# Two layers of mixing and feed-forward: normalizations by halves, four projection pieces in plain f32 between score groups, and another order of the compressed branch

### Which function is being tuned?

```python
for l in range(2):
    h = rmsnorm(x, attn_norm[l])
    (q, kc, vc, ksl, vsl, kwn, vwn, gts, gq, gk, gv, ga, gr, uv) = split_columns(h @ w_in[l])
    o_nsa = nsa_mixer(...)        # gates * (compressed + selected + window attention), 8 heads of 64
    o_gla = gla_mixer(...)        # 4 heads; attn_ij = q_i k_j exp(b_i - b_j), then rmsnorm(o) * silu(r)
    o_sg = spatial_gating(uv, ...)# gelu, layernorm of v, triangular 128x128 matmul, times u
    x = x + concatenate([o_nsa, o_gla, o_sg]) @ w_out[l]
    h = rmsnorm(x, ffn_norm[l])
    x = x + (silu(h @ w_gate[l]) * (h @ w_up[l])) @ w_down[l]
x = rmsnorm(x, final_norm)
# second block: x += mixed attention @ w_out; x += hier_moe(rmsnorm(x)); rmsnorm(x)

def rmsnorm(x, g):
    return x * rsqrt(mean(x * x, -1) + 1e-6) * g
```

### What was edited?

- The last four projection pieces before the attention (`Q1`, `SLC`, `WIN`, `CMP`) are no longer split: TensorE multiplies the raw f32 weights with the f32 activations, 16 matmuls of 256 columns in place of 48 in fp32r. Their 128x2048 rounding on ScalarE and remainder on VectorE fall away; ScalarE copies their results out of PSUM in place of VectorE.
- These pieces stand between the five groups of GLA scores, and the scores now always use banks 0 to 3. The GLA output matmul comes after the transposes of the rotated queries and keys.
- Each normalization squares the residual by halves of 512 columns as its additions end; the second root takes the first half's sum as its bias, the tiles are scaled and transposed one by one, and the table of ScalarE is asked for with a dummy instruction ahead. The last down piece and the last output piece signal single banks.
- In the feed-forward input, ScalarE applies the gain and rounds straight from PSUM, and VectorE forms the remainder from PSUM.
- The compressed scores come ahead of the fourth unit's values, and output piece 1 after the compressed values.

```diff
+UNSPLIT = (P_Q1, P_SLC, P_WIN, P_CMP)
+SPLIT1 = PIECES1 - len(UNSPLIT)
...
-        qr = xT[:, 0:4, :].rearrange("p c t -> p (c t)").rearrange("p (t n) -> p t n", t=TT)
-        kr = xT[:, 4:6, :].rearrange("p c t -> p (c t)").rearrange("p (t k n) -> p t k n", t=TT, k=2)
+        qr = nat[:, :, 0:512]
...
+            def rows_unsplit(l, i, name):
+
+                s = i % SLOTS
+                out = wait_empty(pe, l, name)
+                pe.wait_ge(landed[s], 16 * (l * (PIECES1 // SLOTS) + i // SLOTS + 1))
+                for t in range(TT):
+                    for k in range(KC):
+                        ins = pe.matmul(out[:, t * CW:(t + 1) * CW], xT[:, k, t * P:(t + 1) * P],
+                                        raw[:, s, k * CW:(k + 1) * CW], start=k == 0, stop=k == KC - 1)
+                ins.then_inc(released, 1)
...
-                    for b in range(4):
+                    for b in (0, 2, 1, 3):
                         t, half = b // 2, b % 2
                         for c in range(2):
                             o = c * D + half * 512
@@ -704,26 +733,28 @@
                                         (a_hi[:, c, t * P:(t + 1) * P], a_lo[:, c, t * P:(t + 1) * P]),
                                         (w[0][:, o:o + 512], w[1][:, o:o + 512]),
                                         first and c == 0, last and c == 1)
+                        if last and b != 3:
+                            ins.then_inc(once("sum_bank_done"), 1)
...
-                for n in range(N_LEVEL + 1):
+                def level_scores(n):
...
-                rows_piece(l, P_Q1, "z6")
-                rows_piece(l, P_SLC, "z7")
+
+                level_scores(0)
+                rows_unsplit(l, P_Q1, "z6")
+                level_scores(1)
+                rows_unsplit(l, P_SLC, "z7")
+                level_scores(2)
...
-                rows_piece(l, P_WIN, "z8")
-
+                rows_unsplit(l, P_WIN, "z8")
+                level_scores(3)
+                rows_unsplit(l, P_CMP, "z9")
+                level_scores(4)
+
+                pe.wait_ge(once("rope_ready"), l + 1)
+                transposes(l, ["qT0", "qT1"], qr)
+                out = wait_empty(pe, l, "kT")
+                for k in range(2):
+                    for t in range(TT):
+                        zc = (Z_SLC, Z_WIN)[k]
+                        ins = pe.transpose(out[:, (k * TT + t) * P:(k * TT + t + 1) * P], z[:, t, zc:zc + P], ident)
+                fill(l, "kT", ins)
+                wait_emptied(pe, l, "z9")
+                transposes(l, ["cT"], z[:, :, Z_KC:Z_KC + 256])
                 pe.wait_ge(once("gla_scores_ready"), l + 1)
...
-                prob_transposes(l, 3, 4, Sb)
                 pe.wait_ge(once("kcn_ready"), l + 1)
                 out = wait_empty(pe, l, "kcT")
                 fill(l, "kcT", pe.matmul(out[:, 0:64], kcn[0:64, :], ident[0:64, 0:64], start=True, stop=True))
-                values(l, 3, units[3], pT, o, ["o1_0", "o1_1"], False)
+                prob_transposes(l, 3, 4, Sb)
...
-                out_piece(l, 1)
+                values(l, 3, units[3], pT, o, ["o1_0", "o1_1"], False)
...
+                out_piece(l, 1)
...
+            def take_z(l, i, name):
+                wait_piece(act, piece(l, i))
+                src = bank[use_of(l, name)[0]].rearrange("p (t c) -> p t c", t=TT)
+                empty(l, name, act.activation(z[:, :, i * CW:(i + 1) * CW], src, ACT.Copy))
+                wait_emptied(act, l, name)
+
+            def table(func):
+
+                act.activation(table_dummy, eps_t, func)
+
+            def norm(no, part):
+
+                table(ACT.Sqrt)
+                for h in range(2):
+                    for t in range(TT):
+                        part(h, t)
+                        cs = slice(h * 512, h * 512 + 512)
+                        act.activation(nat[:, t, cs], x[:, t, cs], ACT.Square,
+                                       accum_out=sumsq[:, 2 * h + t:2 * h + t + 1]).then_inc(squared, 1)
+                        if h:
+                            if t == 0:
+                                act.wait_ge(bias_ready, no + 1)
+                            act.wait_ge(squared, 4 * no + 3 + t)
+                            act.activation(rms[:, t:t + 1], sumsq[:, 2 + t:3 + t], ACT.Sqrt, bias=half_bias[:, t:t + 1],
+                                           scale=1.0 / D).then_inc(rms_ready, 1)
+
+            def added(l):
+
+                return lambda h, t: wait_emptied(act, l, f"acc{2 * t + h}")
...
+            def gain_hi(l):
+
+                gain = layer_const("ffn_g")
+                for g in range(4):
+                    src = wait_filled(act, l, f"fT{g}")
+                    for c in range(2):
+                        k = 2 * g + c
+                        ins = act.activation(xT_hi[:, k, :], src[:, c * SEQ:(c + 1) * SEQ], ACT.Identity,
+                                             scale=gain[:, k:k + 1])
+                    ins.then_inc(acts_hi, 1)
...
+            def norm_bias(no):
+
+                dve.wait_ge(squared, 4 * no + 2)
+                dve.tensor_scalar(half_bias, sumsq[:, 0:TT], 1.0 / D, EPS, ALU.mult, ALU.add).then_inc(bias_ready, 1)
+
+            def norm(no, scaled, gain=None):
+
                 for t in range(TT):
-                    ins = dve.tensor_scalar(nat[:, t, :], x[:, t, :], rstd[:, t:t + 1], None, ALU.mult)
-                    if t == 0:
-                        then(ins)
-                return ins
+                    dve.wait_ge(rms_ready, 2 * no + t + 1)
+                    then(dve.reciprocal(rstd[:, t:t + 1], rms[:, t:t + 1]))
+                    if gain is None:
+                        ins = dve.tensor_scalar(nat[:, t, :], x[:, t, :], rstd[:, t:t + 1], None, ALU.mult)
+                    else:
+                        ins = dve.scalar_tensor_tensor(nat[:, t, :], x[:, t, :], rstd[:, t:t + 1], gain, ALU.mult,
+                                                       ALU.mult)
+                    scaled(t, ins)
+
+            def inc_normed(t, ins):
+
+                ins.then_inc(normed, 1)
...
+            def gain_lo(l):
+
+                gain = layer_const("ffn_g")
+                for g in range(4):
+                    name = f"fT{g}"
+                    src = bank[use_of(l, name)[0]]
+                    dve.wait_ge(acts_hi, l * acts_per_layer + 8 + g + 1)
+                    for c in range(2):
+                        k = 2 * g + c
+                        ins = dve.scalar_tensor_tensor(xT_lo[:, k, :], src[:, c * SEQ:(c + 1) * SEQ], gain[:, k:k + 1],
+                                                       xT_hi[:, k, :].bitcast(F32), ALU.mult, ALU.subtract)
+                    empty(l, name, ins)
+                    wait_emptied(dve, l, name)
+                    dve.sem_inc(acts_ready, 1)
...
-                add_output(l, lambda: wait_piece(dve, l * PIECES1 + base + 3 * nunits - 1))
-
-            def add_output(l, done):
-
-                done()
-                for b in range(4):
+
+                def done(n):
+                    if n < 3:
+                        dve.wait_ge(once("sum_bank_done"), l * 3 + n + 1)
+                    else:
+                        wait_piece(dve, l * PIECES1 + base + 3 * nunits - 1)
+
+                add_output(l, done, l * 2 + 2)
+
+            def add_output(l, done, no):
+
+                for n, b in enumerate((0, 2, 1, 3)):
                     t, half = b // 2, b % 2
+                    done(n)
+                    if n == 3:
+                        norm_bias(no)
                     xs_ = x[:, t, half * 512:(half + 1) * 512]
                     empty(l, f"acc{b}", tt(xs_, bank[b][:, :], xs_, ALU.add))
                     wait_emptied(dve, l, f"acc{b}")
...
-                low(l, 6)
...
+                take_levels(0)
...
-                low(l, 8)
-                evac_z(l, 6, "z6")
+                take_levels(1)
...
-                low(l, 9)
-                evac_z(l, 7, "z7")
+                take_levels(2)
+
+                wait_emptied(dve, l, "z6")
+                (q1, q2), (x1, x2) = halves(qr, 8), halves(z[:, :, Z_Q:Z_Q + 512], 8)
+                c_, s_ = (bc(const(n).rearrange(rr, t=TT), 2, 8) for n in ("cos_q", "sin_q"))
+                a_, b_ = (v.rearrange("p (t h f) -> p t h f", t=TT, h=8) for v in (t1, t2))
+                tt(a_, x1, c_, ALU.mult)
+                then(tt(b_, x2, s_, ALU.mult))
+                then(tt(q1, a_, b_, ALU.subtract))
+                tt(a_, x2, c_, ALU.mult)
+                then(tt(b_, x1, s_, ALU.mult))
+                then(tt(q2, a_, b_, ALU.add))
+                take_levels(3)
...
+                gsrc = wait_filled(dve, l, "gla")
+                empty(l, "gla", dve.tensor_copy(go, gsrc[:, :]))
+                wait_emptied(dve, l, "gla")
+                wait_emptied(dve, l, "gla")
+                then(tt(t1, go, go, ALU.mult))
+                h8 = "p (n d) -> p n d"
```

(54 more changed lines are left out.)

238 lines of the change are left out of this document (98 added, 140 removed).

### What does the profiler show before the change?

How to read it: one execution, slowest core, us unless ns; L and a number is a source line. 1 busy time by engine, 2 the same in 40 slices (tenths; PEclk the granted TensorE clock), 3 DMA queues, 4 the chain that set the end, 5 groups by cost and what they waited for, 6 DMA issues and landing times.

```text
span 2008.8 us, 28684 instructions
## 1 busy us (share of the span) xinstructions
PE 1777.6 (88%) x10624; PEld 1580.8 (79%) x10624; DVE 1335.7 (66%) x1445; ACT 1051.0 (52%) x1025; POOL 0.2 (0%) x4
## 2 busy tenths in 40 slices
PE   4789799969788899959989889489999999999995
PEld 4778599969677799858888788468888888888884
DVE  3886544446874544445443446579999999999995
ACT  3445344435262433433332543268888888888883
POOL 0000000000000000000000000000000000000000
PEclk9888899988887899978987899689999999999998
DMA  5232155542231355534321043248898898888883
GB/s 214 86 125 105 43 187 184 182 175 85 92 119 42 128 187 188 188 112 147 126 86 64 19 168 126 100 163 329 333 341 327 334 342 327 334 340 328 334 341 109
DMA packets 53562, 379.77 MB, mean 189 GB/s; under 512 B 6081, under 2 KB 6257, under 8 KB 8177
## 3 DMA queue, kind: packets, MB, share of 16 engines
q1 hardware_dynamic: 52096, 374.78, 50.6%
q10 hardware_dynamic: 1392, 3.97, 0.6%
HBM read 377.68 MB, written 1.05 MB: 189 GB/s over the span
## 4 chain that ended last, share of the span: by engine, by line
PE 63%; DVE 5%; ACT 3%; issue 2%; DVEq 0%; ACTq 0%
PE banks L572 17%; PE banks L574 17%; PE banks L573 17%; PE banks L1060 3%; PE banks L678 2%; PE banks L652 2%; PE banks L1077 1%; PE banks L664 1%; ACT arena L1162 1%; PE banks L623 1%; DVE arena L1473 1%; ACT arena L1172 1%; ACT nat L1126 1%; DVE x L1473 1%; ACT w_hi L1115 0%
## 5 line engine op out<-in xcount | busy, mean ns | idle before, releaser
L1473 DVE TENSOR_TENSOR w_lo<-raw,w_hi 128x2048 fp32r<-128x2048 f32 x301 | 688.1, 2292 | 252.8 <-ACT w_hi L1115 215.6
L1115 ACT ACTIVATE w_hi<-raw 128x2048 fp32r<-128x2048 f32 x146 | 279.1, 1911 | 409.1 <-PE banks L574 389.1
L572 PE MATMUL banks<-w_hi,xT_hi 128*128 128x256 f32 (+2 forms) x1040 | 344.4, 331 | 14.5 <-DVE arena L1756 5.4
L574 PE MATMUL banks<-w_lo,xT_hi 128*128 128x256 f32 (+2 forms) x1040 | 339.3, 326 | 0.0
L573 PE MATMUL banks<-w_hi,xT_lo 128*128 128x256 f32 (+2 forms) x1024 | 332.5, 325 | 0.0
L1405 ACT ACTIVATE w_hi<-raw 128x2048 fp32r<-128x2048 f32 x155 | 295.4, 1918 | 56.1 <-PE banks L574 54.8
L572 PE MATMUL banks<-xT_hi,w_hi 128*128 128x256 f32 x968 | 281.1, 290 | 2.7 <-DVE xT_lo L1473 2.7
L573 PE MATMUL banks<-xT_hi,w_lo 128*128 128x256 f32 x968 | 278.5, 288 | 0.0
L574 PE MATMUL banks<-xT_lo,w_hi 128*128 128x256 f32 x968 | 278.3, 288 | 0.0
L572 PEld LDWEIGHTS banks<-w_hi,xT_hi 128*128 128x128 f32 x1040 | 205.3, 197 | 31.6 <-issue 11.2
L574 PEld LDWEIGHTS banks<-w_lo,xT_hi 128*128 128x128 f32 x1040 | 204.3, 196 | 14.7
(11 more groups left out here) (279 smaller groups left out, 2379.8 us busy)
## 6 DMA issues: line engine op xcount, KB each, us to landing
raw<-in_stream SPq DMA_DIRECT2D x301, 1024.0 KB, 4.8
xT<-in_stream SPq DMA_DIRECT2D x52, 1024.0 KB, 4.8
lc<-in_lc ACTq DMA_DIRECT2D x3, 570.5 KB, 3.9
cc<-in_cc SPq DMA_DIRECT2D x1, 1249.0 KB, 9.0
x<-in_x SPq DMA_DIRECT2D x1, 1024.0 KB, 4.8
out<-nat SPq DMA_DIRECT2D x1, 1024.0 KB, 4.0
lrow<-in_lrow ACTq DMA_DIRECT2D x3, 288.0 KB, 5.1
arena<-in_masks SPq DMA_DIRECT2D x1, 512.0 KB, 13.2
```

What stands on the lines that cost most here:

```text
L572: pe.matmul(out, stat[0], mov[0], start=first, stop=False)
L574: return pe.matmul(out, stat[0], mov[1], start=False, stop=last)
L1115: act.activation(w_hi[:, s, :], raw[:, s, :], ACT.Copy).then_inc(hi_ready, 1)
L1473: return dve.tensor_tensor(out, a_, b_, op)
```

### What were the times without the change?

| what | value |
|---|---|
| median of 3 runs | 2011.39 us (2010.05 to 2012.58) |
| profiled execution, own time | 2010.58 us |
| its span in the trace | 2008.8 us |
| mean granted TensorE clock | 0.918 |
| TensorE busy | 1777.6 us (88%) |
| VectorE busy | 1335.7 us (66%) |
| ScalarE busy | 1051.0 us (52%) |

### Faster or slower?

Faster: a run takes 2.2% less time than it did.

The kernel with the change takes 1967.92 us, median of four runs (1963.76 to 1969.27). The kernel before takes 2011.99 us in the runs beside it (2010.05 to 2016.13). The ratio is 0.9775, 95% interval [0.9753, 0.9797], so the kernel is faster by 2.2%. The profiled execution took 1969.09 us, with a span of 1967.3 us against 2008.8 us.

A forecast was written before the change was run, and what follows sets the result against it. TensorE bounds most of the span, but idles behind VectorE and ScalarE where the change acts. Normalizations 35, projections 16 and compressed branch 4 make 55 us off; with about 5 us kept back, 1961 us, range 1940 to 1984 us.

The forecast's parts named there:

- the right price: Projections: 16 plain f32 matmuls at 0.45 us take 7.2 us a piece against 5.8 us split, 11 us over eight pieces.
- The strongest danger that the prediction named: Projections: f32 matmuls at half the granted clock, 0.9 us each, cost 70 us more, giving about 2025 us; slower 0.04.
- the projections' term: Scores and projections: pieces fill 14.1 us of waits, VectorE's stretch shortens some 12 us a layer; 8 us a layer, 16 us.
- the compressed branch: Attention: reordered TensorE work covers one softmax and fills the wait before the mixers' transposes; 2 us a layer, 4 us.
- The normalizations: Waits for normalized residuals: 7 us off each of four later waits, 7 us together in the second block; 35 us.
- only the last addition, a half of a tile's squares, the root and one scaling stay: Normalizations: by halves, only these remain of the chain that ran one after another; 7 us off each of four later waits.
- 5 us had been held back: Whole kernel: about 5 us kept back from the 55 us for a lower granted clock and copies added to ScalarE.

### Why was the prediction right, and where it was not?

**The main cause.** The kernel got 44 us faster (2011.99 to 1967.92 us), and the profiled span fell by 41.5 us, of which 40.8 lie in the two mixing stages with the normalizations at their ends. The largest single part, judged by what is lost without it, is that TensorE no longer idles while VectorE copies the GLA scores, since a projection piece stands between every two groups of scores: the scores' stage of a layer fell from 45.4 to 37.1 us in the second layer and from 46.5 to 37.1 in the first. With the scores put together again, and everything else as changed, it took 47.7 and 47.5 us, the two mixing stages 25.3 us more and the kernel 1987.56 us. With the pieces split into three fp32r products again, in the new order, it took 38.6 us and the kernel 1976.09 us. So in the second layer the order with split pieces brings 6.8 of the 8.4 us, the plain f32 form without the order leaves the stage 2.3 us longer than before, and on top of the order it brings another 1.6 us: with split pieces VectorE has 34.2 us of work in 39 and keeps TensorE waiting for 6.0 us at the stage's end, with plain ones for 2.8 us. Behind this come the normalizations. The waits for them fell by 23.2 us in the traces. With the squares held back until the sum was whole, and the table loaded only for the root, the kernel took 1981.56 us, 13.6 us more, and these waits were 13.0 us longer; how the other 10 us divide, the scaling and transposing tile by tile among them, no run shows. The rest of the mixing's gain goes with TensorE's clock.

**The f32 pieces cost TensorE more, but the right price was luck.** The prediction put a plain f32 piece at 7.2 us, from a row of eight f32 matmuls in 3.61 us, 0.45 us each, against 5.8 us for a split one. The trace of the changed kernel has 7.17 us. But that row stands for four matmuls, since a plain f32 matmul has two rows in the trace and the kernel issues four there (two tiles by two groups), and it was taken at the lower clock. The window over it in the kernel before, with the granted clock of 0.54 behind GpSimd's time:

```profile
632.75:636.35 3.60, 3.59 (x8) 2.50 (x8) 0.69 (x1) 0.00 (x0) 0.00 (x0) 0.54 0.00 0
```

So one matmul took 0.90 us there, at 1.2 GHz, and takes 0.448 us at 2.4 GHz; two misreadings cancelled. The strongest danger that the prediction named, 0.9 us for a matmul, is thus what this form costs wherever the clock is at its lower level. It did not come because the stage runs at granted clock 1.00, where it was 0.85 before.

**The size of the projections' term was right, its reason only in part.** The prediction counted 8 us a layer for scores and projections: the pieces fill the scores' waits, VectorE's stretch gets 12 us shorter, and TensorE then ends it. From the first scores to the queries' transposes the trace has 8.4 and 9.4 us, 17.8 us in all where 16 were counted, and VectorE has 10.2 us less to do. Filling the waits is what earns this. VectorE's shorter stretch by itself does not: with the scores together it had as little to do, 27.9 us, and the stage was longer than before. TensorE's busy time stayed at 35.2 us although four f32 pieces add 5.5 us to it (28.7 against 23.2), because the clock rose; the prediction counted no gain from the clock here, so that its 8 us fit is in part luck. And TensorE does not quite end the stage. VectorE waits for its scores three times, 6.2 us together, but at the end TensorE waits 2.8 us for VectorE, which forms the remainder of a later piece (2.29 us) before it empties the PSUM bank that the queries' transposes need. By the Trainium skill ("TensorE: Matmul & The Clock Gate", section "HAM oscillation — how this bites in real kernels") waits that recur between bursts of matmuls let the clock fall each time, and work kept without gaps stays at full clock. This stage's windows agree, 0.85 with the gaps before, 1.00 after, 0.86 with the scores together; a stretch of the second block, below, does not.

**A gain behind the stage was not foreseen.** From the first attention scores to the last mixer transposes a layer fell by 6.7 and 5.5 us, 12.2 us in all, where only the compressed branch had been counted, with 4. TensorE's waits in this step did not shrink: they were 9.0 and 9.4 us before, 11.0 and 11.2 us after. Its time outside them fell by 8.7 and 7.2 us. The missing term is the clock: a split matmul starts every 0.21 us at the lower level and every 0.12 us at the higher. In this step the clock was at 1.2 GHz for 39.5 and 37.9 us before and for 27.3 us in each layer after. Without the waits that is 37.3 and 36.4 us before, 21.1 and 21.3 us after; if work goes at half pace there, this is worth 8.1 and 7.5 us, an estimate from these figures, and so the whole of it.

**The compressed branch earned nothing that can be shown.** It had been counted with 4 us. With its old order put back the two mixing stages took only 0.6 us more, as the waits that the new order saved at the compressed values and the output's transposes came back at output piece 2; the medians, 1971.56 against 1967.92 us, do not settle a difference this small.

**The normalizations were over-sized.** The prediction took 35 us for them: 7 us off each of four waits of 11.9 us, and 7 us in the second block. It was 23.2 us: the two middle waits fell by 5.17 us each, the layer ends by 1.05 and 4.98 us, the second block's middle one by 0.15 us, the last by 6.73 us. A new wait of 3.09 us in each feed-forward's input took some of it back. The average hid that the four waits were of different kinds: 7.35 us twice, 12.98 us at the first layer's end, and 19.90 us at the second's, where two normalizations follow each other. And the step "only the last addition, a half of a tile's squares, the root and one scaling stay" failed at the layer ends. There a remainder on VectorE (2.29 us) and a rounding on ScalarE (1.91 us) of the next layer's third piece come first, so all four additions and all squares still lie behind TensorE's last matmul. With the additions put ahead of the remainder alone the two waits were 9.88 and 15.02 us, hardly better than 11.93 and 14.92; with both the rounding and the remainder put behind the normalization they were 5.43 and 8.51 us, and the kernel took 1958.46 us, though 2.2 us of that gain came from its first wait, with one piece less to prepare. At the first layer's end the turn of VectorE's loop, 3.5 to 3.6 us without work, is what remains; before the change ScalarE's squares and root ran beside it. The Trainium skill ("Runtime: NRT & Kernel Launch", section "Instruction fetch mechanics") says that a taken branch to instructions not at hand has to fetch them first. The trace has the idle time behind the loop's end and none at the end of the second layer, which agrees, but no run here took the loop away.

**Part was given back by the clock, as the prediction allowed with 5 us.** The second block's stretch up to its middle normalization, whose work the change hardly touches, took 405.62 us in place of 399.15. Its length follows the time that TensorE's clock was at 1.2 GHz in it, while TensorE's waits in it stay between 41.5 and 44.0 us:

| kernel | at 1.2 GHz, us | length, us |
|---|---|---|
| changed, scores together | 74.8 | 395.65 |
| before | 85.1 | 399.15 |
| changed, normalization after the sum | 86.6 | 400.61 |
| changed, pieces split again | 95.6 | 402.81 |
| changed, additions ahead of the remainder at the layer ends | 101.8 | 405.55 |
| changed, compressed branch in the old order | 101.8 | 405.60 |
| the change whole | 101.8 | 405.62 |
| changed, rounding and remainder behind the normalization | 106.3 | 406.69 |

In the changed kernel the clock lies at its lower level for 44 us at a time in this stretch, from 1068 us on, while TensorE waits only 3.5 us in all. So here the clock stayed down although the work had hardly a gap. A window of the changed kernel and one of the kernel before, near the same point of the work:

```profile
1080.00:1090.00 10.00, 10.00 (x39) 8.67 (x39) 4.05 (x11) 1.88 (x9) 0.00 (x0) 0.50 0.01 2
```

```profile
1120.00:1130.00 10.00, 8.66 (x62) 7.20 (x60) 7.98 (x22) 6.14 (x21) 0.00 (x0) 1.00 0.00 0
```

So 39 matmuls in 10 us, against 62. The same happens within one kernel: with the normalizations held back, the step from the compressed scores to the last mixer transposes took 23.6 us in the first layer and 19.9 us in the second, by the same instructions, with 18.9 and 10.7 us of it at 1.2 GHz. This step is also where the kernel with split pieces lost 7.0 of its 12.4 us in the two mixing stages. So of the differences between runs here some 4 us a layer and up to 11 us in the second block go with the clock; why it falls earlier in one run than in another stays open.

**On balance** the predicted 1961 us were 7 us too low. The normalizations brought 12 us less than counted. The scores' stage with the step behind it brought 4 us more (20.4 against 16), the attention's step 8 us more (12.2 against 4, by the clock), and 5 us had been held back. Against that 14.4 us came on elsewhere: 8.9 us behind the layers, 2.7 us in the feed-forward stretches (the new waits of 3.09 us in their input included, the waits at their ends not), 2.2 us in the mixing stages' other steps and 0.6 us at the start. That the total came so near is partly luck: terms too large, terms that were missing and the price of the f32 pieces made up for each other. In the profiled spans that is 35 + 16 + 4 = 55 us forecast, 41.5 us found.

### What carries over to other kernels?

Where one engine waits between bursts for another, count besides the wait also the time at the lower clock behind it, and fill the gap with work that needs neither the slow engine nor its results. The order brings the gain; a form that costs TensorE more and the slow engine less is worth it only where the slow engine would still end the stage. Before counting a finer hand-over (per bank, per half) as gained, look at what the receiving engines do at that moment: one prefetched piece ahead in their order undoes it, and it has to go from every engine of the chain. Do not average waits that have different causes. Before taking a price from a row of the trace, look at how many rows one operation has there and at the granted clock over it.

### What did the runs show that was not expected?

- The second block up to its middle normalization, whose work hardly differs between the kernels, took from 395.65 to 406.69 us, in line with the time at 1.2 GHz: 11.0 us more for 31.5 us more of it. A change's effect on this kernel is uncertain by several microseconds from this alone; the four runs of the kernel with the compressed branch in the old order spanned 12 us.
- A plain f32 matmul of 256 columns stands in the trace as two rows, 0.448 us together at 2.4 GHz and 0.90 us at 1.2 GHz.
- The turn of a loop over the layers cost VectorE 3.5 to 3.6 us without work; where the remainder of 2.29 us stood between the last addition and the turn, 0.98 us were left.
- A table load took 1.28 us, and asked for ahead by a dummy instruction it ran before the last sums; but the dummy that brings the next function's table (1.28 us) and a rounding (1.9 us) then stood ahead of the feed-forward's input, a new wait of 3.09 us in each layer.
